# Top-k threshold search split between VectorE and ScalarE, with the masks built right behind it

**Trace summary.** One profiled execution on the slowest core, in us unless ns is written; L12 is line 12 of the kernel. 1 busy time (PEld: TensorE's weight loads), 2 busy tenths in 40 slices (PEclk: granted clock), 3 DMA queues, 4 the chain that ended last, 5 costly groups with the idle time before them and its releaser, 6 DMA issues.

```text
span 1910.6 us, 30853 instructions
## 1 busy us (share of the span) xinstructions
PE 1764.5 (92%) x10574; PEld 1279.1 (67%) x10574; DVE 1065.3 (56%) x2089; ACT 445.3 (23%) x847; POOL 280.2 (15%) x502
## 2 busy tenths in 40 slices
PE   8799968788789999999999899888799999999996
PEld 6366723554666777777777676455476777777775
DVE  4689987687603646553223666787504646552224
ACT  2300125576413110100001301455414110100001
POOL 3201311222210000000000011333100000000000
PEclk9899988999889999999999999899999999999998
DMA  6421174997631121222222133999511122222222
GB/s 215 146 72 69 42 283 144 353 334 283 259 142 56 67 87 71 84 74 80 79 76 89 67 131 135 340 386 385 197 56 56 67 88 71 84 74 81 79 76 72
DMA packets 96397, 264.97 MB, mean 139 GB/s; under 512 B 13761, under 2 KB 21186, under 8 KB 95746
## 3 DMA queue, kind: packets, MB, share of 16 engines
q0 software_dynamic: 47648, 170.42, 24.2%
q1 hardware_dynamic: 44962, 86.47, 12.8%
q10 hardware_dynamic: 3648, 6.24, 1.0%
HBM read 255.27 MB, written 7.82 MB: 138 GB/s over the span
## 4 chain that ended last, share of the span: by engine, by line
PE 71%; DVE 14%; DMA 5%; issue 3%; ACT 3%; DVEq 2%; ACTq 1%; SPq 0%; POOLq 0%; POOL 0%
PE ps L678 44%; PE ps L608 7%; DVE arena L2131 5%; PE ps L1101 5%; DMA arena<-in_kv_c 3%; PE ps L623 3%; DMA arena<-in_kv_ab 2%; PE ps L992 1%; PE ps L1216 1%; DVE xs L1836 1%; DVE arena L1834 1%; PE ps L1006 1%; PE ps L1035 1%; DVE arena L2312 1%; PE ps L1115 1%
## 5 line engine op out<-in xcount | busy, mean ns | idle before, releaser
L678 PE MATMUL ps<-arena,wring 128*128 128x288 f32 x1248 | 318.0, 406 | 0.0
L678 PE MATMUL ps<-arena 128*128 128x288 f32 x1216 | 310.6, 406 | 0.0
L678 PEld LDWEIGHTS ps<-arena,wring 128*128 128x128 f32 x1248 | 237.1, 190 | 65.5
L678 PEld LDWEIGHTS ps<-arena 128*128 128x128 f32 x1216 | 231.0, 190 | 63.8
L520 POOL DMA_DIRECT2D wring<-in_weights x174 | 92.9, 534 | 1129.4 <-PE ps L678 741.2
L608 PE MATMUL ps<-hs,wring 128*128 128x288 f32 x960 | 241.4, 414 | 11.2 <-DVE hs L1798 8.1
L608 PEld LDWEIGHTS ps<-hs,wring 128*128 128x128 f32 x960 | 185.6, 194 | 65.0 <-issue 13.0
L678 PE MATMUL ps<-hs,wring 128*128 128x288 f32 x736 | 188.6, 406 | 0.0
L678 PEld LDWEIGHTS ps<-hs,wring 128*128 128x128 f32 x736 | 139.8, 190 | 38.6
L443 POOL DMA_DIRECT2D arena<-in_kv_ab x128 | 69.5, 543 | 290.7 <-PE ps L992 155.4
L1868 DVE TENSOR_TENSOR arena<-wring 128x512 f32<-128x512 f32 x60 | 41.3, 688 | 111.5 <-PE ps L678 111.1
(11 more groups left out here) (352 smaller groups left out, 2511.4 us busy)
## 6 DMA issues: line engine op xcount, KB each, us to landing
wring<-in_weights POOLq DMA_DIRECT2D x178, 512.0 KB, 3.7
arena<-in_kv_ab SPq DMA_DIRECT2D x128, 320.0 KB, 5.0
arena<-in_kv_ab POOLq DMA_DIRECT2D x128, 320.0 KB, 6.5
arena<-in_kv_c SPq DMA_DIRECT2D x128, 256.0 KB, 7.6
arena<-in_kv_c POOLq DMA_DIRECT2D x128, 256.0 KB, 6.1
arena<-in_w_v_ab SPq DMA_DIRECT2D x1, 2560.0 KB, 9.0
xs<-in_x_t SPq DMA_DIRECT2D x4, 576.0 KB, 6.5
out_y_t<-xs SPq DMA_DIRECT2D x8, 288.0 KB, 2.3
```

Of the source, the lines that this page charges most:

```text
L678: mm = pe.matmul(banks[:, which], w[:, k], y[:, k], start=(start and k == 0), stop=(stop and k == 3))
```

**Timings so far.**

- median of 3 runs: 1910.23 us (1909.06 to 1917.49)
- profiled execution: 1912.42 us, span 1910.6 us
- granted TensorE clock, mean: 0.966
- TensorE busy: 1764.5 us (92%)
- VectorE busy: 1065.3 us (56%)
- ScalarE busy: 445.3 us (23%)
- GpSimd busy: 280.2 us (15%)
- counting in the search, line 2131: 91.3 us, 124 instructions
- projection blocks, line 608, 90 to 280 us: 102.2 us, 416 matmuls

**Reference program.**

```python
logits = jnp.einsum('bthd,bsd->bths', q_idx, k_idx) * IDX_DIM ** -0.5
score = jnp.einsum('bth,bths->bts', w_idx, jax.nn.relu(logits))
score = jnp.where(causal[None], score, -jnp.inf)
_, sel = lax.top_k(score, n_sel)          # n_sel = min(256, n_keys // 4)
# attention of q over k[sel], v[sel]
```

**Change tried.** Prompt tiles are counted on ScalarE: the activation computes the sign of guess minus score and sums it along the row, and VectorE compares that sum with a limit on the doubled scale. Each round both engines hand over by two semaphores. The tallies are placed between ScalarE's evictions by a fixed table. The prompt scores are scaled by 2^24, and a repair of one count per prompt tile fixes the last place of the threshold. The loop over rounds is unrolled. The three prompt masks are now built right behind the sample mask, before the attention loop.

```diff
+        ROUNDS = 31
+        LIFT, TINY, NEXT = 2.0 ** 24, 2.0 ** -126, 2.0 ** -24 * (1 + 2.0 ** -10)
+        TALLIED_AT = {N_I: 0, N_I + 1: 3, N_I + 2: 6, N_I + AT_V: 9, N_I + AT_V + 1: 30, N_I + AT_V + 2: 31}
+        TALLIED_AT_V = (13, 16, 20, 23, 27)
...
+            def tally(r):
+
+                act.wait_ge(guessed, r + 1)
+                for j in (3, 2, 1):
+                    op = act.activation(junk[j], flip[j], ACT.Sign, bias=guess[r % 2][:, j:j + 1].bitcast(F32), scale=-1.0,
+                                        accum_out=cnt[:, j:j + 1])
+                op.then_inc(tallied, 1)
+
+            tallies = 0
             for j in range(N_I, N_AB):
+                for r in range(tallies, TALLIED_AT.get(j, ROUNDS)):
+                    tally(r)
+                tallies = TALLIED_AT.get(j, ROUNDS)
                 act.wait_ge(w_used, G_AB + j + 1)
...
                 for t in range(5 if j == N_I + AT_V else 0):
                     m = P if t < 4 else NS
+                    for r in range(tallies, TALLIED_AT_V[t]):
+                        tally(r)
+                    tallies = TALLIED_AT_V[t]
                     act.wait_ge(vtok_ready, t + 1)
...
-            def search_round(now, new):
-
+            def search_round(r):
+
+                now, new = guess[r % 2], guess[1 - r % 2]
                 held = now[:, 0:4]
-                for j in range(4):
-                    dve.tensor_scalar(junk[j], flip[j], held.bitcast(F32)[:, j:j + 1], None, ALU.is_ge, ALU.add, accum_out=cnt[:, j:j + 1])
+                dve.tensor_scalar(junk[0], flip[0], held.bitcast(F32)[:, 0:1], None, ALU.is_ge, ALU.add, accum_out=cnt[:, 0:1])
...
                 dve.tensor_scalar(mask_f[:, 0:1], cnt[:, 0:1], other, kk[:, 0:1], ALU.add, ALU.is_lt)
-                dve.tensor_tensor(mask_f[:, 1:4], cnt[:, 1:4], kk[:, 1:4], ALU.is_lt)
-                dve.drain()
-                dve.copy_predicated(new[:, 0:4], mask_f.bitcast(I32), new[:, 4:8])
+                dve.wait_ge(tallied, r + 1)
+                dve.tensor_tensor(mask_f[:, 1:4], cnt[:, 1:4], kk_t, ALU.is_gt)
+                dve.drain()
+                dve.copy_predicated(new[:, 0:4], mask_f.bitcast(I32), new[:, 4:8]).then_inc(guessed, 1)
+                dve.drain()
+
+            def exact_tiles():
+
+                held = guess[ROUNDS % 2][:, 1:4].bitcast(F32)
+                dve.scalar_tensor_tensor(low, held, TINY, held, ALU.is_ge, ALU.mult)
+                dve.drain()
+                dve.scalar_tensor_tensor(high, low, NEXT, low, ALU.mult, ALU.add)
+                dve.drain()
+                for j in range(1, 4):
+                    dve.tensor_scalar(junk[j], flip[j], high[:, j - 1:j], None, ALU.is_ge, ALU.add, accum_out=cnt[:, j:j + 1])
+                dve.drain()
+                dve.tensor_tensor(mask_f[:, 1:4], cnt[:, 1:4], kk[:, 1:4], ALU.is_ge)
+                dve.drain()
+                dve.copy_predicated(low, mask_f[:, 1:4].bitcast(I32), high)
                 dve.drain()
...
-            search_round(guess[0], guess[1])
-            with dve.Fori(0, 5):
-                for _ in range(3):
-                    search_round(guess[1], guess[0])
-                    search_round(guess[0], guess[1])
-            dve.tensor_tensor(thr_b, guess[1][:, 0:4].bitcast(F32), sgn, ALU.mult)
...
+            for r in range(ROUNDS):
+                search_round(r)
+            exact_tiles()
+            dve.tensor_tensor(thr_b[:, 0:1], guess[ROUNDS % 2][:, 0:1].bitcast(F32), sgn[:, 0:1], ALU.mult)
+            dve.tensor_tensor(thr_b[:, 1:4], low, drop, ALU.mult)
...
+            for j in range(1, 4):
+                chosen(j)
             dve.memset(s_a[:, KN:KPAD], 0.0)
             dve.memset(z_b[:, KN:KPAD], 0.0)
             dve.drain()
             dve.wait_ge(rope_done, 10)
...
-                if 1 <= t < 4:
-                    chosen(t)
                 if t < UNITS_A:
                     q_max(t)
```

More of the change, by code:

```diff
@@ L262, in trunk @@
         pen_ready = sem("pen_ready")
+        guessed, tallied = sem("guessed"), sem("tallied")
         iw_a, iw_b, iw_c, iw_read = sem("iw_a"), sem("iw_b"), sem("iw_c"), sem("iw_read")
@@ L269, in trunk @@
             PH[kind] = {n: sem(f"p{kind}_{n}") for n in
-                        ("qk", "read", "max", "exp", "soft", "turned", "turn_out", "pv", "out")}
+                        ("qk", "max", "exp", "soft", "turned", "turn_out", "pv", "out")}
+        PH["AB"]["read"] = sem("pAB_read")
         SM = {}
@@ L376, in trunk @@
         cnt, sgn, kk, thr_b, mask_f, above, rest = (selw[:, 4 * j:4 * j + 4] for j in range(7))
+        low, high, lift, drop, kk_t = (selw[:, 44 + 4 * j:47 + 4 * j] for j in range(5))
         init_s = selw[:, 40:41]
@@ L2160, in _ @@
             dve.tensor_tensor(kk, kk, C["topk_neg"], ALU.add)
-            for j in range(4):
-                dve.tensor_scalar(flip[j], scores[j], sgn[:, j:j + 1], None, ALU.mult)
+            dve.tensor_scalar(lift, sgn[:, 1:4], LIFT, None, ALU.mult)
+            dve.tensor_scalar(drop, sgn[:, 1:4], 1.0 / LIFT, None, ALU.mult)
             dve.drain()
-            search_round(guess[0], guess[1])
-            with dve.Fori(0, 5):
-                for _ in range(3):
-                    search_round(guess[1], guess[0])
-                    search_round(guess[0], guess[1])
-            dve.tensor_tensor(thr_b, guess[1][:, 0:4].bitcast(F32), sgn, ALU.mult)
+            dve.scalar_tensor_tensor(kk_t, kk[:, 1:4], -2.0, C["topk_neg"][:, 1:4], ALU.mult, ALU.add)
+            for j in range(1, 4):
+                dve.tensor_scalar(flip[j], scores[j], lift[:, j - 1:j], None, ALU.mult)
+            dve.drain()
+            dve.tensor_tensor(kk_t, kk_t, C["topk"][:, 1:4], ALU.add)
+            dve.drain()
+            dve.sem_inc(guessed, 1)
+            dve.tensor_scalar(flip[0], scores[0], sgn[:, 0:1], None, ALU.mult)
+            dve.drain()
+            for r in range(ROUNDS):
[3 more added lines that the diff above has]
+            dve.tensor_tensor(thr_b[:, 1:4], low, drop, ALU.mult)
             dve.drain()
@@ L2192, in _ @@
                 dve.sem_inc(SM["ab"]["pen_all" if part else "staged"], 1)
-            dve.memset(s_a[:, KN:KPAD], 0.0)
-            dve.memset(z_b[:, KN:KPAD], 0.0)
-            dve.drain()
-            dve.wait_ge(rope_done, 10)
             def chosen(j):
@@ L2213, in chosen @@
                 dve.drain()
+            for j in range(1, 4):
+                chosen(j)
+            dve.memset(s_a[:, KN:KPAD], 0.0)
+            dve.memset(z_b[:, KN:KPAD], 0.0)
+            dve.drain()
+            dve.wait_ge(rope_done, 10)
             ph, sm = PH["AB"], SM["ab"]
```

**Effect.** Change in run time: -0.47%.

Seven runs of the changed kernel gave a median of 1903.16 us (1898.85 to 1910.35) against 1913.25 us for seven of before. The ratio is 0.9953 with a 95% interval of 0.9934 to 0.9972: 9 us shorter, between 5.4 and 12.6. The profiled execution took 1902.2 us, span 1900.3 us. The span moves with TensorE's granted clock between executions of this same kernel, from 1897.0 us at 0.972 to 1908.5 us at 0.964, so single times are poor evidence here.

The account below looks back on a forecast made before the run. The prediction took TensorE to bound the projections, with nearly all 40 us saved in the search off the path. Its terms, 4.75 + 4 + 1 - 1, gave about 9 us and 1901 us, 8 in 10 between 1894 and 1909.

Parts of the forecast that it names:

- TensorE sets the time through the projections: Input projections: TensorE, not the search, sets the time; from 220 to 240 us it is busy for all 20 us.
- A round takes 2.7 to 2.8 us through both engines and the search about 100 us: Threshold search beside the projections: 2.7 to 2.8 us a round instead of 4.56, 31 rounds in about 100 us instead of 139.
- term of 1 us for late evictions: Value projections, 18 rounds in about 45 us with least slack: ScalarE's evictions come later, 1 us taken off the gain.
- Repair, sample mask and prompt masks fit in before 244 us, about 28 us of work: Before the projections end near 244 us: repair about 4 us, sample mask 12 us and three prompt masks about 12 us fit.
- 4.75 us of waiting for the sample mask goes: At 249.32 us: TensorE's wait of 4.75 us for the sample mask goes, all of it counted as gain.
- the first term: First part of the forecast sum: 4.75 us gained as TensorE's wait for the sample mask at 249.32 us goes.
- Two of three prompt masks are hidden, the last costs about 4 us, and smaller waits 1 us: First attention steps: two masks hide behind cache loads; the last, before scores at 278.05 us, gives about 4 us, smaller waits 1.
- The strongest rival: Value projections: 3.4 us rounds make evictions late, hold TensorE some 25 us, end near 1925 us; slower by over 0.5%: 0.09.

**Why the prediction was right, and where its terms were off.**

**The main cause.** The changed kernel took 0.9953 of the time before (0.9934 to 0.9972), about 9 us less; forecast was 1901 us, also about 9 us less, and 1903.16 us was measured. Search and sample mask used to end after the projections and now end before them, and only that part of the 58 us saved in the search counts. The gain comes from two waits at the start of attention that the early end of the search lets go. TensorE no longer waits 4.75 us for the sample mask, and the last prompt mask, 4.9 us of VectorE, no longer stands in front of a softmax. With the search split but the prompt masks left in the attention loop, the kernel kept 3.6 us of the 9 (ratio 0.9981, 0.9962 to 0.9999), and step 8 of its attention loop began 5.3 us later than with the masks ahead of attention.

**"TensorE sets the time through the projections": right.** They took 149.6 us before and 149.5 us after. With 20 of the 31 rounds of the changed kernel taken out the time stayed (0.9950 against 0.9953), though VectorE had 58 us less work and ScalarE 37 us less. The change itself shortened the search by about 58 us (from 138.6 us between the first count and the last copy to 80.7 us). In the kernel before, the chain of waits did run through that search, but search and sample mask lasted only some 9 us beyond the projections (VectorE read the first prompt scores at 253.59 us, and TensorE had them at 244.56 us); the rest of the 58 us bought nothing but room for the prompt masks.

**"A round takes 2.7 to 2.8 us through both engines and the search about 100 us": too long.** A round took 2.57 us and the search some 81 us. The forecast took 1.8 us off an average round of 4.56 us, but that average held instructions stretched beside GpSimd's work (a tiny one took 3.15 us instead of 0.16 us at 189.60 us); most rounds of the kernel before took about 4.12 us (224.77 to 228.89 us, for one). It also added the evictions to the rounds; but ScalarE was idle for 14.7 us between tallies, and an eviction of 0.65 us fits in that slack. The three tallies of a round need 1.9 us, as estimated. The term of 1 us for late evictions was therefore 0: the projections ran through in 149.5 us.

**"Repair, sample mask and prompt masks fit in before 244 us, about 28 us of work": right, but the 28 us became 39.** They ran from 184.7 to 223.7 us. VectorE's work now meets GpSimd's rotation there (see the last section). 21 us remained before the first scores, so this cost nothing.

**"4.75 us of waiting for the sample mask goes": the wait goes, 3.8 us stay.** TensorE was first 7.7 us ahead at step 2: 4.75 us of that wait, 1.3 us of a wait for VectorE in front of step 2, and 1.5 us because the matmuls behind the long wait had run at half clock. Then it waited 6.37 us for a cache group instead of 1.24 us. The ring's first reload was issued 5.6 us earlier and landed only 3.4 us earlier, as it now met the stores of the new values, which were still on their way (the small one took 11.4 us to land instead of 8.8). With these stores moved five steps on, the wait was 3.61 us and step 8 began 2.0 us sooner. The rest is probably the rate of the loads, which no run tests. The forecast had named the cache loads as what hides two of the three masks; it did not apply that to the first term.

The windows view of the changed kernel and then of the one with the stores moved shows the collision (span, busy us of PE, PEld, DVE, ACT and POOL, granted clock; the last two columns are the DMA engines' busy share and GB/s, both directions):

```profile
248.00:252.00 4.00, 4.00 (x33) 1.16 (x29) 2.91 (x8) 1.67 (x6) 2.03 (x4) 1.00 0.99 356
```

```profile
248.00:252.00 4.00, 4.00 (x30) 1.15 (x26) 3.00 (x7) 1.69 (x5) 2.21 (x4) 1.00 0.70 203
```

With the stores in place the engines are full from the moment the reload is issued. "DMAs issued from the SP (Sync), ACT (Scalar) and POOL (GPSIMD) queues all run on the same 16 DMA engines and interleave", says the Trainium skill (Trainium Kernel Development and Optimization, Key Constraints); the trace agrees, with ScalarE's stores holding back SyncE's and GpSimd's loads by 2.8 us.

**"Two of three prompt masks are hidden, the last costs about 4 us, and smaller waits 1 us": right in kind, 5.3 us in sum.** With the masks back in the attention loop and the search still split, step 3 came only 0.5 us later, with two masks built by then. The third delayed the exponential behind it by 4.85 us, and step 8 began 5.3 us later, part of it because TensorE ran at a lower clock behind the waits.

So the sum of 9 us held, but its terms moved: 3.8 + 5.3 in place of 4.75 + 4 + 1 - 1. The first term was about 1 us too high, the deduction for late evictions 1 us that never came; that such errors cancel is luck. The mechanism, two waits that go at the start of attention, is what the runs show.

**The strongest rival, a round so long that every value eviction is late, did not come.** It needed a round of 3.4 us, and a round took 2.57 us; what a longer round would have done to TensorE was not tried. But moving the masks ahead of attention does lengthen the kernel when the search is not shortened: that alone gave 1.0023 (1.0004 to 1.0042), as TensorE then waited 11.16 us for VectorE's read of the first prompt scores.

**What to carry to other kernels.**

Work saved on an engine that runs beside a full TensorE is worth only what stuck out behind TensorE's work and what it lets you move out of the next stage: 58 us of search saved gave 9 us. Count such a change by the waits that end at the boundary, and ask what the earlier start will meet there; here the loads of the cache ring and a store of finished results took back part of it. Two edits can depend on each other: the masks' move gave 5 us with the split search and lost 4 us without it.

**What the runs showed of the hardware that was not expected.**

Some instructions of VectorE and GpSimd slow each other when both work on SBUF tiles. The same instruction of the sample mask, in the kernel before, where GpSimd is idle, and in the changed one, where it rotates queries:

```profile
247.16 0.75 DVE L2186 SCALAR_TENSOR_TENSOR arena<-arena 128x512 f32<-128x512 f32 x1
```

```profile
193.21 1.66 DVE L2232 SCALAR_TENSOR_TENSOR arena<-arena 128x512 f32<-128x512 f32 x1
```

GpSimd's 576-column products, 1.42 us beside the old search, took up to 1.92 us beside the masks, here one of before and then one of after:

```profile
189.93 1.42 POOL L549 TENSOR_TENSOR arena<-arena,cst 128x576 f32<-128x576 f32 x1
```

```profile
192.40 1.92 POOL L556 TENSOR_TENSOR arena<-arena,cst 128x576 f32<-128x576 f32 x1
```

The Trainium skill (Trainium Architecture — The Big Picture, What this means for kernel authors) says that within the engine side only the port pair shared by VectorE and GpSimd contends, and that it is a lock and not a split of bandwidth. The trace agrees that TensorE stays out of it: a block of 32 projection matmuls took 7.76 us beside the two and 7.76 us later. VectorE's instruction grew by 0.91 us, less than the length of one GpSimd instruction, which fits a lock; these rows alone do not rule out shared bandwidth. A tiny instruction of the old search was held for longer than one such product, 3.15 us instead of 0.16 us, in a stretch where GpSimd ran two of them back to back (from 189.93 to 192.71 us):

```profile
189.60 3.15 DVE L2132 TENSOR_TENSOR isel<-isel 128x8 int32<-128x8 int32 x1
```

The counts of the search were not slowed: all 31 of the changed kernel took 1.345 to 1.348 us, also those beside GpSimd's products.

The long wait for the cache also cost TensorE its clock. In the windows view of the changed kernel (span, then PE, PEld, DVE, ACT, POOL, granted clock) it fell from full speed, 2.4 GHz, to half, 1.2 GHz, while TensorE stood idle:

```profile
256.00:258.00 2.00, 0.00 (x0) 0.00 (x0) 0.78 (x1) 1.19 (x4) 1.69 (x4) 1.00 1.01 410
258.00:260.00 2.00, 0.00 (x0) 0.00 (x0) 0.00 (x0) 0.12 (x2) 0.00 (x0) 0.74 1.03 398
260.00:262.00 2.00, 0.11 (x4) 0.11 (x8) 0.00 (x0) 0.00 (x0) 0.00 (x0) 0.50 1.03 396
```

The eight matmuls of line 989 behind it, which read the awaited cache group, took 1.94 us instead of 1.07 us in the step before, and the sixteen of line 999 took 2.99 us instead of 1.90 us: the wait of 6.37 us cost 2 us more than itself. The wait that the change removed had the same price in the kernel before, whose clock had fallen to half as well. There the two matmuls behind the 4.75 us took 2.07 us instead of 1.10 us a step later, and the next eight took 1.62 us instead of 1.06 us, together 1.5 us more:

```profile
248.00:252.00 4.00, 2.68 (x6) 0.70 (x10) 3.65 (x5) 0.00 (x0) 0.00 (x0) 0.50 0.96 352
```
